# Expert gate and up weights loaded as whole matrices of 1 MB, with one landing count and one release per step

## The edit

Each gate and each up matrix is loaded by one DMA of 1 MB, 8 KB contiguous per partition, in place of two DMAs of 512 KB with 4 KB per partition. The two halves share one landing count, which TensorE awaits ahead of half 0, and one release, which TensorE gives after half 1. The bytes, the matmuls and their order are as before.

```diff
-    gu = [[[m.at(base[k] + (24 * e + 8 * h) * KB, f"gu{k}{e}{h}", [P, 2, 4, HID]) for h in range(2)] for e in range(2)] for k in range(2)]
+    gu = [[m.at(base[k] + 24 * e * KB, f"gu{k}{e}", [P, 2, KD, HID]) for e in range(2)] for k in range(2)]
...
-        def load_gate_up(e, k, x, h):
+        def load_gate_up(e, k, x):
             for j, name in enumerate(("w_e_gate", "w_e_up")):
-                src = A[name][0, e].rearrange("a (p h k) c -> p a h (k c)", h=2, k=4)[:, 0, h]
-                sp.dma_start(gu[k][x][h][:, j].rearrange("p k c -> p (k c)"), src).then_inc(gu_landed[k][h], 16)
+                sp.dma_start(gu[k][x][:, j].rearrange("p k c -> p (k c)"),
+                             A[name][0, e].rearrange("a (p k) c -> p (a k c)", k=KD)).then_inc(gu_landed[k], 16)
...
 def load_pair(q, k, first):
-            for h in range(2):
-                sp.wait_ge(gu_used[h], q + (-1))
-                for x in range(2):
-                    load_gate_up(who[x], k, x, h)
+            sp.wait_ge(S["gu_used"], q + (-1))
+            for x in range(2):
+                load_gate_up(who[x], k, x)
...
 def load_quad(q):   # q == N_PAIR + N_WIDE: the same with n = q - 1, k = 0 and n = q, k = 1
-                for h in range(2):
-                    sp.wait_ge(gu_used[h], q)
-                    for x in range(4):
-                        load_gate_up(who[x], x // 2, x % 2, h)
+                sp.wait_ge(S["gu_used"], q)
+                for x in range(4):
+                    load_gate_up(who[x], x // 2, x % 2)
...
 def gate_up(r, h, kind):
-                              gu[x // 2][x % 2][h][:, :, k, :], start=h == 0 and k == 0, stop=h == 1 and k == 3)
-            last.then_inc(gu_used[h], 1)
+                              gu[x // 2][x % 2][:, :, 4 * h + k, :], start=h == 0 and k == 0, stop=h == 1 and k == 3)
+            if h:
+                last.then_inc(S["gu_used"], 1)
...
 def step(q, r, fills, kind=PAIR, after=PAIR, first=False):
             for k, n in fills:
-                pe.wait_ge(gu_landed[k][0], n * 64)
+                pe.wait_ge(gu_landed[k], n * 64)
             gate_up(r, 0, kind)
...
-            for k, n in fills:
-                pe.wait_ge(gu_landed[k][1], n * 64)
             gate_up(r, 1, kind)
```

More of the change, by code:

```diff
@@ L316, in build @@
     ws_gu_landed ws_dn_landed sh_gate_up sh_silu sh_hid sh_turned sh_hidT sh_down
-    gu0_landed0 gu0_landed1 gu1_landed0 gu1_landed1 dn_landed0 dn_landed1 numbered by_expert_turned by_expert_ready perm_ready placed place_read order_ready
-    gu0_used gu1_used dn_used half_down sel_ready gathered fill_act fill_dve weights_summed cw_parts cw_ready
+    gu_landed0 gu_landed1 dn_landed0 dn_landed1 numbered by_expert_turned by_expert_ready perm_ready placed place_read order_ready
+    gu_used dn_used half_down sel_ready gathered fill_act fill_dve weights_summed cw_parts cw_ready
     pair_silu pair_hid hid_turned hid_copied slots_turned selT_ready y_hi y_lo scattered
@@ L322, in build @@
     raw_landed = [S["raw0"], S["raw1"], S["raw2"]]
-    gu_landed = [[S["gu0_landed0"], S["gu1_landed0"]], [S["gu0_landed1"], S["gu1_landed1"]]]
+    gu_landed = [S["gu_landed0"], S["gu_landed1"]]
     dn_landed = [S["dn_landed0"], S["dn_landed1"]]
-    gu_used = [S["gu0_used"], S["gu1_used"]]
     pair_free = [S["pair0"], S["pair1"]]
@@ L435, in load_quad @@
                 for n, k in ((q - 1, q % 2), (q, 1 - q % 2)):
-                    for h in range(2):
-                        sp.wait_ge(gu_used[h], n)
-                        for x in range(2):
-                            load_gate_up(who[2 * k + x], k, x, h)
+                    sp.wait_ge(S["gu_used"], n)
+                    for x in range(2):
+                        load_gate_up(who[2 * k + x], k, x)
                     sp.wait_ge(S["dn_used"], n)
@@ L452, in load_fixed @@
         def load_fixed(q):
-            for h in range(2):
-                for x in range(2):
-                    load_gate_up(slice(2 * q + x, 2 * q + x + 1), q, x, h)
+            for x in range(2):
+                load_gate_up(slice(2 * q + x, 2 * q + x + 1), q, x)
             for x in range(2):
@@ L1284, in step @@
                 shared_expert()
-            act.wait_ge(S["gu1_used"], q + 1)
+            act.wait_ge(S["gu_used"], q + 1)
             A_(sil[:, 0], ps[:, G_BANK, 0:HID], ACT.Silu).then_inc(S["pair_silu"], 1)
```

## The computation

```python
def block(inp):                      # for a block of 128 tokens, all 64 experts
    xb, cb = inp                     # cb: weight of each token in each expert, 0 where not chosen
    hid = jax.nn.silu(jnp.einsum('nd,edh->neh', xb, w_e_gate)) * jnp.einsum('nd,edh->neh', xb, w_e_up)
    hid = hid * cb[..., None].astype(hid.dtype)
    return jnp.einsum('neh,ehd->nd', hid, w_e_down)
# w_e_gate, w_e_up: (64, 1024, 256); w_e_down: (64, 256, 1024); all float32, 1 MB a matrix and expert
```

## Baseline

| | |
|---|---|
| time, median of 3 runs | 877.19 us (877.04 to 878.28) |
| the profiled execution's own time | 875.65 us |
| its span in the trace | 873.7 us |
| TensorE (PE) busy | 791.9 us, 91% |
| VectorE, ScalarE, GpSimd busy | 39%, 28%, 8% |
| moved from and to memory | 263.27 MB, 301 GB/s over the span |
| packets on the main DMA queue | 69760, 256.53 MB |
| gate and up loads | 256 of 512 KB |
| down loads | 64 of 1024 KB |

### Profiler output for the unedited kernel

How to read it: one execution, slowest core, us unless ns; L and a number is a source line. 1 busy time by engine, 2 the same in 40 slices (tenths; PEclk the granted TensorE clock), 3 DMA queues, 4 the chain that set the end, 5 groups by cost and what they waited for, 6 DMA issues and landing times.

```text
span 873.7 us, 12591 instructions
## 1 busy us (share of the span) xinstructions
PE 791.9 (91%) x4966; PEld 529.7 (61%) x4966; DVE 342.4 (39%) x533; ACT 245.5 (28%) x363; POOL 73.0 (8%) x43
## 2 busy tenths in 40 slices
PE   1999998999999998899999999999999999797562
PEld 1999986999998986654545545454545445333221
DVE  6465849547465675742221212222221312101105
ACT  2345435776553422311111111111111111101000
POOL 1010003001344081000000000000000000000000
PEclk9999998999998999699999999999999999899877
DMA  9975353253434248969999999999999999999991
GB/s 318 284 251 160 134 193 107 93 186 100 142 97 145 97 145 311 415 210 415 412 412 414 413 414 412 414 413 413 415 411 414 411 414 412 367 414 390 411 396 75
DMA packets 75726, 263.27 MB, mean 301 GB/s; under 512 B 11168, under 2 KB 12064, under 8 KB 66720
## 3 DMA queue, kind: packets, MB, share of 16 engines
q1 hardware_dynamic: 69760, 256.53, 76.5%
q10 hardware_dynamic: 5920, 6.08, 2.5%
HBM read 260.48 MB, written 2.10 MB: 301 GB/s over the span
## 4 chain that ended last, share of the span: by engine, by line
PE 77%; DMA 7%; DVE 7%; SPq 3%; ACT 2%; issue 2%; POOL 2%; ACTq 0%; DVEq 0%; POOLq 0%
PE ps L908 21%; PE ps L532 14%; PE ps L981 10%; PE ps L887 6%; PE ps L917 5%; PE ps L522 4%; DMA gu<-in_w_e_up 4%; PE ps L779 3%; DMA dn<-in_w_e_down 2%; PE ps L798 2%; SPq L409 2%; PE ps L811 2%; PE ps L689 2%; DMA rawL<-in_w_in 1%; DVE wlo L1375 1%
## 5 line engine op out<-in xcount | busy, mean ns | idle before, releaser
L908 PE MATMUL ps<-gu,xg 128*64 128x512 f32 (+1 forms) x1088 | 209.0, 638 | 26.2 <-DMA gu<-in_w_e_up 26.2
L908 PEld LDWEIGHTS ps<-gu,xg 128*64 128x64 f32 (+1 forms) x1088 | 64.9, 134 | 164.5 <-issue 157.0
L532 PE MATMUL ps<-aT,whi 128*128 128x256 f32 x800 | 152.6, 289 | 3.9 <-DVE aT L1400 3.8
L532 PEld LDWEIGHTS ps<-aT,whi 128*128 128x128 f32 x800 | 129.2, 196 | 5.5 <-DVE aT L1400 4.3
L1375 DVE TENSOR_TENSOR wlo<-rawL,whi 128x2048 fp32r<-128x2048 f32 x43 | 99.7, 2321 | 55.1 <-ACT whi L1056 55.0
L532 PE MATMUL ps<-aT,wlo 128*128 128x256 f32 x400 | 114.7, 287 | 0.0
L981 PE MATMUL ps<-dn,hidT 128*64 128x512 f32 (+1 forms) x544 | 102.2, 597 | 2.6 <-DMA dn<-in_w_e_down 2.6
L1825 DVE SCALAR_TENSOR_TENSOR hid<-ps,small,sil 128x256 f32<-128x256 f32 x28 | 13.6, 484 | 215.3 <-ACT sil L1286 215.3
L1056 ACT CAST whi<-rawL 128x2048 fp32r<-128x2048 f32 x43 | 81.8, 1908 | 40.4 <-DMA rawL<-in_w_in 17.7
L532 PEld LDWEIGHTS ps<-aT,wlo 128*128 128x128 f32 x400 | 78.5, 196 | 0.0
L1286 ACT ACTIVATE sil<-ps 128x256 f32<-128x256 f32 x28 | 10.8, 386 | 223.1 <-PE ps L908 223.1
(11 more groups left out here) (250 smaller groups left out, 825.2 us busy)
## 6 DMA issues: line engine op xcount, KB each, us to landing
gu<-in_w_e_gate SPq DMA_DIRECT2D x128, 512.0 KB, 10.1
gu<-in_w_e_up SPq DMA_DIRECT2D x128, 512.0 KB, 11.8
dn<-in_w_e_down SPq DMA_DIRECT2D x64, 1024.0 KB, 11.4
rawL<-in_w_in SPq DMA_DIRECT2D x36, 512.0 KB, 5.6
rawL<-in_w_gate SPq DMA_DIRECT2D x32, 512.0 KB, 4.3
rawL<-in_w_out SPq DMA_DIRECT2D x8, 512.0 KB, 4.4
rawL<-in_w_br_diff SPq DMA_DIRECT2D x4, 512.0 KB, 4.0
xin<-in_x SPq DMA_DIRECT2D x2, 512.0 KB, 6.7
```

The lines of the kernel that those rows point to most:

```text
L532: last = mm(ps[:, bank, off:off + TOKENS], wv[w][:, k, c0:c0 + P], aT[:, a, 4 * half + k, :], start=first, stop=half == 1 and k == 3 and ( ...
L908: last = mm(ps[c:c + w, G_BANK, :].rearrange("p (j c) -> p j c", j=2), xg[r // 2][:, 4 * h + k, (r % 2) * P + c:(r % 2) * P + c + w], gu[x ...
```

## A guess before measuring

The four-expert steps at the end were taken to set the time: lost overlap and restarts against faster 8 KB loads put the last down products at 854.4 to 857 against 853.0, likeliest 2.6 us more, 879.8 us, range 876.3 to 886.0.

## On the chip

The edit hardly moved the run time (+0.5%).

| | before | after |
|---|---|---|
| time, median | 877.12 us (876.41 to 878.28, 4 runs) | 881.72 us (879.45 to 882.43, 4 runs) |
| the profiled execution's own time, and its span | 875.65, 873.7 us | 879.45, 877.5 us |
| TensorE busy | 791.9 us, 91% | 785.4 us, 90% |
| TensorE idle ahead of gate and up products, for DMA | 26.2 us | 38.0 us |
| packets on the main DMA queue | 69760 | 51328 |

The ratio of the times is 1.005, with a 95% interval of 1.003 to 1.0071: slower by 4.6 us, 0.5%.

What follows compares the result with a forecast made beforehand.

Steps and rivals of the forecast that it cites:

- lose overlap: Four-expert steps: half 0 can no longer run while half 1 lands; next loads go out at 757.3 instead of 754.27.
- No cost in the loop: Two-expert steps: TensorE never waits, so a load issued 3.5 us later costs nothing there directly.
- slower case: 8 KB packets bring no rate, 3.6 us lost at the loop's start persist, each step pays again: some 9 us, 886.
- The rate, 3% from 8 KB pieces: Gate and up loads: if 8 KB is the reason, four experts' matrices land in 19.8 us instead of 20.6.
- The first four-expert step: Start of the tail: weights issued 3.4 us later without backlog, landing near 747.5, products ending near 757.2, about as before.
- The price of each later step: Later four-expert steps: each costs 2 us of restart, 19.8 us of gate and up and 9.9 us of down.
- The faster end: Tail: 4 KB loads, not restarts, slow it; first four-expert step fed at 745, end 3 us sooner, 874; chance of faster 0.13.

## Review

### Why the prediction was right in direction and too small in size

The prediction said: the loop, balanced between TensorE and the DMA stream, doesn't change; the last steps, of four experts each, lose overlap, gain some rate from 8 KB pieces, and end 2.6 us later, at 879.8 us. Measured was 881.72 us, 4.6 us above before.

**The main cause, shown.** In the four-expert steps both buffer sets are used by one step, so nothing can be loaded for the next until a part is released. With one landing and one release per step the whole of the gate and up products stands between the last byte landed and the next load's issue. Only the down loads bridge that, and they ran out: the DMA engines, busy all of the last 103 us before, were idle for about 10.7 of the last 106.8 us after, some 5 of them in one piece around 756 us. With the halves kept apart, as loads of 512 KB, in these four steps alone, and the rest of the change made, the kernel took 873.7 us, 7 to 8 us less than the changed kernel and 2.6 us less than before. With the joint counts alone and the old loads it took 895.65 us, 19.3 above before: the loss is theirs, and the larger loads hide 14 to 15 us of it.

**No cost in the loop: right for this change.** The loads issued about 3.5 us later never made TensorE wait there, and the whole change confined to the two-expert steps made the kernel faster. It holds because the 8 KB pieces give the stream some slack. With the old 512 KB loads and the release alone joined (884.53 us, +8.2), TensorE did not wait in the loop either, but down loads landed 14.5 us after their issue in place of 10.7, and the first four-expert step began 3.8 us later, the later end of the mixer taken off. The forecast's slower case named such a loss, and put it at 3.6 us.

**The rate, 3% from 8 KB pieces: right, and only a part.** The forecast took it from windows of the kernel before, 421 and 424 against 403 and 409 GB/s; a third pair shows 416 and 411, so they alone were thin evidence. With 1 MB loads cut in 4 KB pieces the stream moved 412 to 413 GB/s in the four-expert steps where the changed kernel moved 426, and the kernel took 889.56 us, so pieces of 8 KB in place of 4 are worth some 8 us here. The prediction missed a second effect: half a matrix, read as every other 4 KB, moved in places at 254 to 279 GB/s in the four-expert steps, with the DMA engines busy. Joint counts with halves that lie in one piece (other rows of the same weights, the same work) took 888.92 us in place of 895.65, 11.7 and 19.3 us above before. The kernel before has such windows too (281 GB/s at 760 us), so whole matrices removed more than 3%. The Trainium skill, "DMA: Bandwidth & Descriptors", section "Rules for kernel authors", advises 1 MiB or more per DMA for bandwidth. No run here shows a gain in time from the size as such: 512 KB loads in one piece and 1 MB loads in 4 KB pieces gave 888.92 and 889.56 us, and both kept 413 GB/s in the loop. Some slow windows (274 and 348 GB/s) were left with the first and not with the second; their cause is open.

**The first four-expert step: mis-sized.** Its products were to start near 747.5 and end near 757.2; they started at 749.43 and ended at 758.1, and the next loads went out at 758.35 instead of the forecast 757.3.

**The price of each later step: the term that failed.** The prediction put 21.8 us from a step's first load to its products: 2 us of restart and 19.8 us for the 8.39 MB of gate and up. It took 23.7 us (789.78 to 813.51) and 22.3 us (822.81 to 845.06):

```profile
789.78:813.51 23.73, 7.99 (x63) 4.85 (x63) 3.21 (x7) 2.37 (x5) 0.00 (x0) 0.73 0.96 395
822.81:845.06 22.25, 6.18 (x46) 3.16 (x46) 2.53 (x6) 1.78 (x4) 0.00 (x0) 0.77 0.96 394
```

At 395 and 394 GB/s these stretches moved 9.4 and 8.8 MB, not 8.39. The rest, 1.0 and 0.4 MB, can only be other loads, and nearly all of it the down loads queued behind: in the 2 us before 789.8 the stream ran at 389 GB/s, but in the 1 us after it at 49, so little of the older ones was left. At the 423 to 426 GB/s of full windows all the bytes take 22.1 and 20.7 us, which leaves 1.6 us of restart each time. So the restart and the rate were about right, and what the sum left out is that down loads share the engines before the last gate and up bytes land (an estimate from these rows: 2.3 and 0.9 us).

Against that, the products after a wait took 9.1 and 8.7 us and not 9.7. Together this put the last down products at 856.82, near the upper end of the forecast 854.4 to 857; the prediction took 2.6 out of 1.4 to 4. The last 0.8 us of the 4.6 lie between the profiled executions and the medians.

**A gain that was not in the argument.** The wait for gate and up loads grew by 11.8 us, 26.2 to 38.0, and the profiled time by only 3.8. In the last two steps before, each half of the products followed a wait of its own and ran in part at a granted clock of 0.50, 23.1 us in four halves; with one landing there are two groups and 17.8 us. So one wait less per step gives back some 5 us of slow starts.

**The other sides.** The faster end, 874 us, asked that the loads and not the restarts set the time of the last steps; that is what the kernel with the halves kept apart in the four-expert steps showed, 873.7 us, but with joint counts the restarts won. The slower case, 886 us if 8 KB brought no rate, was too low: with 1 MB loads in 4 KB pieces the kernel took 889.56 us. From a later step's first load to its products it took 25.1 and 24.7 us (797.61 to 822.72, 831.89 to 856.58), where the prediction's own terms give 2 us and 20.6 us at the slower rate.

### What to carry to other kernels

Here larger loads paid where each contiguous piece grew or a gap in what is read closed, and a smaller number of DMAs showed no further gain in time. Ahead of joining landing or release counts, look at each stretch for two things: how many buffer sets a step leaves free, and whether the stream has slack. With one free set and 8 KB pieces the join cost nothing; with one free set and the old loads, whose 413 GB/s lay under the 417 that TensorE asked for, it left the stream 3.8 us behind to the end of the loop; with no free set it emptied the DMA queue. Where both stages exist, change one and keep the finer counts in the other.

### What the runs showed of the hardware

- Loads of 1 MB in pieces of 8 KB per partition moved at 423 to 426 GB/s over 16 us with the engines busy, the same loads in 4 KB pieces at 412 to 413. The Trainium skill, "DMA: Bandwidth & Descriptors", section "Where 436 GB/s comes from", puts the limit at 435 GB/s on the SBUF side and about 358 GB/s for memory per core (a stack's rate divided by two cores), and says that the memory side binds. Here, with one core running, the stream held 413 to 418 GB/s for hundreds of us: under the first figure, and above the second, which did not bind.
- Loads of 512 KB that read every other 4 KB of a matrix fell to 254 GB/s for a few us with the engines 0.97 busy, in the four-expert steps; the same loads kept 413 GB/s in the loop. Loads of 512 KB in one piece had such windows too (274 GB/s, 1.01 busy), though not in the last step. A busy DMA engine is thus no proof of a full rate.
- A load's landing can wait for bytes that were queued behind it: between the issue of 8.39 MB of gate and up and the products that wait for them, 9.4 and 8.8 MB were moved.
- TensorE's granted clock was 0.50 (1.2 GHz) at the end of the waits of 15 us, 0.50 to 0.71 in the last 2 us of those of 5 to 7 us, and 0.50 when the products behind them began, so a group that takes 7.1 us without a wait took 8.7 to 9.1 us after one in the changed kernel. Two waits with half the products behind each took 11.0 and 12.1 us of products in a step.
